# A block with attention and mLSTM: decay tiles later in ScalarE's order, low parts of weights in four operations on GpSimd

### What does this kernel compute?

```python
p_l, p_c = h_lat @ w_in, h_ctx @ w_in              # q, k, v, o, gates of the mLSTM; q, k, v of attention
q, k = silu(centred_dwconv(p[..., q and k], conv_w) + conv_b)      # 5 taps
# mLSTM, per chunk and head, in both directions
log_d = b[..., :, None] - b[..., None, :] + lic[..., None, :]
dmat = exp(where(tril, log_d, -inf) - m_t[..., None])              # the decay tiles
h = (q k^T * dmat) v + inter * q C, over its normaliser
# attention: 8 heads, blocks of 128 queries, 3 blocks of keys and 256 context keys
s = concat([where(valid, q k_band^T, -inf), q k_ctx^T]) * scale
m = max(s.max(-1), sink)
a = (exp(s - m) @ v) / (exp(s - m).sum(-1) + exp(sink - m))
y = concat([readout(h), a], -1) @ w_out
```

### What was edited?

ScalarE makes all of a pair's decay tiles at the pair's end, behind the exponents, the rows, the sink columns and the first taps. GpSimd makes a low part, 128x1024, in four operations of two K tiles each (128x256); only the last one signals.

```diff
         def proj_low_pool(pool, u):
...
-                nc.gpsimd.tensor_tensor(low[:, :, cols], p_raw[:, q % 2], high[:, :, cols].bitcast(F32),
-                                        ALU.subtract).then_inc(p_lo, 1)
+                for k in range(0, KD, 2):
+                    last = nc.gpsimd.tensor_tensor(low[:, k:k + 2, cols], p_raw[:, q % 2, k:k + 2],
+                                                   high[:, k:k + 2, cols].bitcast(F32), ALU.subtract)
+                last.then_inc(p_lo, 1)
...
             for p in range(ATT_PAIRS - 1):
                 keep_pair_act(act, p)
...
-                decays = list(decays_in(p))
-                for i in decays[:1]:
-                    decay_tile_act(act, i)
                 exponent_act(act, 2 * p + 2)
                 exponent_act(act, 2 * p + 3)
                 pair_rows_act(act, p)
...
                 for j in groups_done(p):
                     group_act(act, j)
-                for i in decays[1:]:
+                for i in decays_in(p):
                     decay_tile_act(act, i)
```

### What does the profiler show before the change?

One profiled execution on the slowest core, in us unless ns is written; L12 is line 12 of the kernel. 1 busy time (PEld: TensorE's weight loads), 2 busy tenths in 40 slices (PEclk: granted clock), 3 DMA queues, 4 the chain that ended last, 5 costly groups with the idle time before them and its releaser, 6 DMA issues.

```text
span 2127.8 us, 31643 instructions
## 1 busy us (share of the span) xinstructions
PE 2091.4 (98%) x11508; PEld 1768.0 (83%) x11510; DVE 1527.0 (72%) x2520; ACT 905.6 (43%) x1631; POOL 192.8 (9%) x212
## 2 busy tenths in 40 slices
PE   8999999999999999999999999999999999999998
PEld 4888888888888888899878878877888888888886
DVE  5778888777648878675665465866867777767787
ACT  4622222222237446542565555734532323336445
POOL 0000000000000001090111002821000000000001
PEclk9999999999999999999999999999999999999999
DMA  8144444555459664733231002732244434349773
GB/s 298 33 142 147 149 134 129 160 167 159 129 186 348 193 215 148 209 101 117 74 108 41 21 21 66 182 109 99 75 134 140 136 104 153 123 139 341 257 234 112
DMA packets 261841, 310.38 MB, mean 146 GB/s; under 512 B 19350, under 2 KB 164686, under 8 KB 261710
## 3 DMA queue, kind: packets, MB, share of 16 engines
q1 hardware_dynamic: 261422, 308.52, 45.4%
q10 hardware_dynamic: 288, 0.13, 0.0%
HBM read 242.13 MB, written 66.45 MB: 145 GB/s over the span
## 4 chain that ended last, share of the span: by engine, by line
PE 86%; DVE 4%; DMA 3%; ACT 2%; issue 1%; POOL 1%; SPq 1%; DVEq 0%; POOLq 0%; ACTq 0%
PE psum L1327 11%; PE psum L1328 11%; PE psum L1329 11%; PE psum L1527 6%; PE psum L1529 6%; PE psum L1528 6%; PE psum L2056 3%; PE psum L2058 3%; PE psum L2057 3%; PE psum L1347 2%; PE psum L1346 2%; PE psum L1345 2%; PE psum L3078 2%; PE psum L875 2%; PE psum L876 2%; PE psum L877 2%
## 5 line engine op out<-in xcount | busy, mean ns | idle before, releaser
L1327 PE MATMUL psum<-x_mix_h,x_op_h 128*128 128x512 f32 x640 | 251.2, 393 | 1.3 <-DVE v_sum L1135 1.2
L1328 PE MATMUL psum<-x_mix_l,x_op_h 128*128 128x512 f32 x640 | 249.8, 390 | 0.0
L1329 PE MATMUL psum<-x_mix_h,x_op_l 128*128 128x512 f32 x640 | 249.5, 390 | 0.0
L1527 PE MATMUL psum<-s_high 128*128 128x512 f32 x616 | 240.0, 390 | 0.3 <-DVE s_low L1514 0.3
L1528 PE MATMUL psum<-s_low,s_high 128*128 128x512 f32 x616 | 239.9, 389 | 0.0
L1529 PE MATMUL psum<-s_high,s_low 128*128 128x512 f32 x616 | 239.9, 389 | 0.0
L1514 DVE TENSOR_TENSOR s_low<-s_raw,s_high 128x1024 fp32r<-128x1024 f32 x154 | 186.9, 1217 | 50.5 <-ACT s_high L1475 50.5
L1475 ACT ACTIVATE s_high<-s_raw 128x1024 fp32r<-128x1024 f32 x154 | 161.3, 1057 | 124.1 <-PE psum L1529 56.3
L1019 ACT ACTIVATE x_op_h<-raw 128x512 fp32r<-128x512 f32 x140 | 86.1, 627 | 203.6 <-PE psum L1329 121.1
L1019 ACT ACTIVATE x_op_h<-w_sum 128x512 fp32r<-128x512 f32 x160 | 97.1, 625 | 162.9 <-DVE w_sum L997 107.1
L1327 PEld LDWEIGHTS psum<-x_mix_h,x_op_h 128*128 128x128 f32 x640 | 120.4, 188 | 25.4 <-issue 1.8
(11 more groups left out here) (408 smaller groups left out, 5069.6 us busy)
## 6 DMA issues: line engine op xcount, KB each, us to landing
raw<-in_ffn_w SPq DMA_DIRECT2D x88, 512.0 KB, 5.4
f_terms<-g_half SPq DMA_DIRECT2D x154, 256.0 KB, 2.3
s_raw<-f_terms SPq DMA_DIRECT2D x154, 256.0 KB, 3.2
s_raw<-in_ffn_w SPq DMA_DIRECT2D x154, 256.0 KB, 4.0
ada_slice<-in_w_ada SPq DMA_DIRECT2D x112, 256.0 KB, 3.1
c_raw<-in_ffn_w SPq DMA_DIRECT2D x22, 512.0 KB, 3.5
p_raw<-in_w_in SPq DMA_DIRECT2D x22, 512.0 KB, 4.0
early<-in_w_ada SPq DMA_DIRECT2D x16, 512.0 KB, 6.6
```

Source lines behind the costliest of these rows:

```text
L1327: nc.tensor.matmul(o, wh[:, k], high(k), start=i < 4 and k == 0, stop=False, skip_group_check=i > 3)
L1328: nc.tensor.matmul(o, wh[:, k], low(k), start=False, stop=False, skip_group_check=i > 3)
L1329: last = nc.tensor.matmul(o, wl[:, k], high(k), start=False, stop=k == KH - 1, skip_group_check=i > 3)
L1527: nc.tensor.matmul(o, h[:, 0, rows], h[:, 1], start=i == 0 and q in (0, 1, 6), stop=False, skip_group_check=True)
```

### How long did it take before?

| | |
|---|---|
| median of 3 runs | 2130.36 us (2124.75 to 2131.63) |
| profiled execution: its span | 2127.8 us |
| TensorE matmul busy | 2091.4 us (98%) |
| VectorE busy | 1527.0 us (72%) |
| ScalarE busy | 905.6 us (43%) |
| GpSimd busy | 192.8 us (9%) |
| DMA queue q1, share of 16 engines | 45.4% |
| one low part on GpSimd (10 of them from 1000 to 1300), mean | 2.39 us |

### What was predicted before the run?

TensorE was taken to set the time in the attention pairs, with 7.9 us of waits as about the most to regain; 3.2 us stays gained, less something for short operations: 2130.4 less about 3 is 2127.0 us, range 2122.0 to 2131.5.

### What happened to the run time?

Change in run time: +0.19%.

The change made the kernel slightly slower: 2133.35 us median of 20 runs (2128.46 to 2140.46) against 2130.5 us of the kernel before (20 runs), a ratio of 1.0019, 95% interval [1.0012, 1.0027] (the two medians alone are 2.85 us apart, 1.0013). The profiled execution of the change has a span of 2137.5 us, among its longer ones; 4.6 us of its difference to the one before lie ahead of the first pair and behind the last, so only the stage of the pairs is compared here.

The account below looks back on a forecast made before the run.

Parts of the forecast that it names:

- the wait comes back as one for near_pT: Pair with two late tiles: masks come no sooner, so the 3.19 us returns as a longer wait for near_pT near 1106.
- the old wait: TensorE's 3.19 us wait for probabilities, after ScalarE stood 4.50 us before the decay tile at 1092.14.
- 3.2 of the 6.4 us of waits for probabilities: Attention pairs: 3.2 us stays gained, from pairs with early enough masks and scalings no longer waiting for a whole low part.
- the sum: Whole kernel: 2130.4 us less about 3 gives 2127.0 us.
- at the same moment: Next pair's near_pT copy: the returning 3.19 us wait was expected near 1106, with the last mask there at about 1105.
- short operations on GpSimd free VectorE: VectorE's scaling, 2.75 us beside GpSimd's low parts, no longer waits for a whole low part; part of the 3.2 us.
- The way to slower: Two pieces push each of two mask chains by 2.3 us, tiles now ahead of turned-probability copies: 2135 us; slower 0.07.

### Why was the prediction wrong?

The main cause: the change took late decay tiles out of the way of the exponents and put them in the way of the next pair's copies of turned probabilities, which TensorE waits for just as much. Behind one pair with two tiles the second mask came at the end of a fixed chain (low parts, two stores, load, mask), ScalarE reached the copy (`near_pT`) at 1113.54, TensorE stood 4.48 us and then ran at a granted clock of 0.50. Two pair periods (from one pair's first transpose on TensorE to the next one's) grew from 18.1 to 25.8 us. With the new order alone the kernel took 2133.43 us, a ratio of 1.0015 [1.0005, 1.0025], as slow as with the whole change (1.0019 [1.0012, 1.0027]); with a fourth buffer for the tiles added to the change, which brings those masks sooner, it took 2127.09 us, 0.998 [0.9969, 0.999], and the longer of the two periods fell from 15.59 to 8.75 us.

- **Right: the wait comes back as one for near_pT.** The prediction said that the masks don't come sooner, because their chain starts at GpSimd's low parts, and that both tiles of the pair then stand ahead of the next copy. The chain took 15.0 us from the end of the low parts to the copy, 14.7 before, and the copy waited for it: TensorE's wait there grew from 1.02 to 4.48 us, by 3.46, where the prediction had the 3.19 us of the old wait come back.
- **Wrong: that 3.2 of the 6.4 us of waits for probabilities would stay gained.** All 6.4 us went, but the waits for copies rose from 2.1 to 11.4 us, so TensorE waited 2.9 us more in all. Besides the one of 4.48 us there are seven smaller waits for copies, 7.0 us together, where before there were three of 1.1 us; the sum had nothing for them. The tiles now stand right ahead of the copies, 1.28 us of ScalarE's time each, so the copies come late even where the mask is early. Only one of the seven, of 1.50 us, lies behind a late mask, which GpSimd makes after two low parts. The fourth buffer leaves all seven as they are. (The sum also took more than its terms give: 2130.4 less 3.2 is 2127.2, and something was to go off that gain, while the forecast was 2127.0.)
- **Wrong by omission: the clock.** The period with the long wait was 15.59 us with a wait of 4.48, and 9.44 with a wait of 1.02 before. Without the waits that is 11.1 against 8.4 us: 2.7 us went to the fall of the granted clock to 0.50, which the sum had no term for. With the new order alone a wait of 3.63 us was followed by the same fall; with the fourth buffer the wait there was 0.34 us, the clock stayed at 1.00, and the period without the wait took 8.4 us.
- **Mis-sized: "at the same moment".** Measured from the first transpose of the pair in which the low parts are made, these ended after 8.4 us before, 9.5 us with the new order alone and 10.9 us with the change: 1.2 us because two tiles now stand ahead of the copies, behind which the weights are rounded, and 1.4 us because two low parts took 6.11 us in place of 4.75. The prediction had up to 2.3 us for the latter.
- **Right in its kind: short operations on GpSimd free VectorE.** A scaling beside the low parts took 0.82 us, where one took 2.75 us, and the last 22 periods, 20 of them without decay tiles, got 2.1 us shorter (2.3 us with the four operations alone). The Trainium skill, Trainium Architecture — The Big Picture, section "What this means for kernel authors", calls the port that VectorE and GpSimd share "an exclusive lock (not a bandwidth split)". From that one would infer, though the page does not say it, that a scaling waits for about one of GpSimd's operations, and the traces agree: a scaling took 0.55 us just after the low parts, 2.75 beside operations of 2.39 us and 0.82 beside operations of 0.79.
- **The way to slower had the right place and the wrong lever.** It had tiles ahead of the copies, but took its price, 4.6 us, from the longer low parts. With the four operations alone, in the old order, the kernel took 2129.67 us, 0.9993 [0.9983, 1.0004]: they pay for themselves.

In sum the stage of the pairs grew by 5.1 us in the profiles: -0.5 in the first seven periods, +7.7 in the next two, -2.1 in the other 22.

### What carries over to other kernels?

An operation that may wait for late data holds up whatever stands behind it in its engine's order, so before it is moved, ask which operation comes next there and who waits for that; moving it behind one urgent operation puts it ahead of another. Where the data's chain is fixed, as here by three buffers and a store ahead of each load, another buffer removed the wait, while another order only chose who had it. And a wait of TensorE costs more than its length if the clock falls behind it: here 2.7 us on top of 4.48.

### What was not expected of the hardware?

The granted clock did not follow the length of TensorE's wait alone. It stayed at 1.00 behind 3.19 us in the kernel before, and fell to 0.50 behind 3.63 us with the new order alone, 4.06 with the four operations alone and 4.48 with the change. With the tiles ahead of the taps it fell behind 1.84 us, after TensorE had been busy without a wait from 1070 on, with ten transposes last; behind the next wait of that run, 2.42 us, it stayed at 1.00. Here are the windows around the wait of 1.84 us:

```profile
1092.00:1094.00 2.00, 2.00 (x13) 1.67 (x12) 1.18 (x3) 0.29 (x3) 2.00 (x3) 1.00 0.84 246
1094.00:1096.00 2.00, 0.63 (x6) 0.39 (x4) 0.00 (x0) 1.57 (x6) 0.39 (x1) 1.00 0.36 66
1096.00:1098.00 2.00, 1.53 (x10) 1.02 (x12) 1.70 (x4) 1.30 (x4) 0.00 (x0) 0.93 1.04 326
1098.00:1100.00 2.00, 2.00 (x20) 1.75 (x18) 1.93 (x4) 0.14 (x1) 0.00 (x0) 0.50 0.05 15
1100.00:1102.00 2.00, 2.00 (x8) 1.59 (x7) 1.69 (x5) 1.84 (x7) 0.00 (x0) 0.72 0.73 236
```

The columns are those of the windows above. The two levels, 0.50 and 1.00, are the 1.2 and 2.4 GHz that the Trainium skill names in TensorE: Matmul & The Clock Gate, Part 1. What set the fall behind the short wait is open.
